# A two-layer trunk: the first block transposes x itself and scales each unit's result by the norm's roots

### Which function is being tuned?

```python
D_MODEL, BATCH, SEQ, DEPTH = 1024, 1, 2048, 2

def rmsnorm(x, g):
    xf = x.astype(jnp.float32)
    y = xf * lax.rsqrt(jnp.mean(xf * xf, axis=-1, keepdims=True) + RMS_EPS)
    return (y * g.astype(jnp.float32)).astype(x.dtype)

def even_layer(x, norm_g, w_in, conv_w, pool_w, pool_scale, w_out):
    h = rmsnorm(x, norm_g)
    xa, bg, cg, gate_a, u, gate_b = split_cols(h @ w_in, EVEN_SIZES)   # six parts of 512
    ya = short_conv_mixer(xa, bg, cg, conv_w) * jax.nn.silu(gate_a)     # bg * conv3(cg * xa)
    yb = pool_mixer(u, pool_w, pool_scale) * jax.nn.silu(gate_b)        # windows 2, 4, 8, 16
    return x + jnp.concatenate([ya, yb], axis=-1) @ w_out

def odd_layer(x, norm_g, w_in, i_bias, f_bias, sinks, w_out):
    h = rmsnorm(x, norm_g)
    (cq, ck, cv, gate_c, dq, dk, dv, di, df, do, gate_d) = split_cols(h @ w_in, ODD_SIZES)
    att = sliding_window_attention(...)   # blocks of 128 see themselves and the block before them
    mem = mlstm(...)                      # chunks, with a state C, n, m that starts at zero
    yc = att * jax.nn.silu(gate_c)
    yd = mem * jax.nn.sigmoid(do) * jax.nn.silu(gate_d)
    return x + jnp.concatenate([yc, yd], axis=-1) @ w_out

def reference(x, ...):
    x = even_layer(x, ...)
    x = odd_layer(x, ...)
    return rmsnorm(x, final_norm)
```

### What does the change do?

In the first block only: tiles of x are transposed as loaded, ScalarE multiplies by the norm's weight (one value per partition) as it moves them from PSUM, and the roots are left out there. The roots are put on a diagonal, TensorE spreads them over all partitions by one product with a square of ones, ScalarE copies that row out of PSUM, and VectorE multiplies each of the 24 units of the input projection by it in PSUM before anything reads the unit. The weight comes in as eight rows and is turned by TensorE, in place of a broadcast load; x's loads and the first halves' are in another order; GpSimd makes the roots after its eighth split; five memsets go to VectorE. Where the history is empty (the first chunk of the memory, the first block of the attention), its products, masks and sums are left out.

```diff
-WARM, WARM_GAPS = 18, (4, 4)
-POOL_SETUP = 50
...
+WARM, WARM_GAP = 9, 5
+POOL_SETUP = 45
...
+        weight_rows, weight_col = res[0:KT, 2, 0:P], work[:, 2704:2704 + KT]
+        row_scale = work[:, 2816:2816 + TB]
+        root_diag, ones_square = proj[:, 3584:3584 + TB], proj[:, 2640:2640 + P]
...
             load_first_x(0)
             load_first_x(1)
-            sp.dma_start(gain[:, :], even_norm[0].partition_broadcast(P)).then_inc(s_gain, 16)
             stage_half(0)
+            load_first_x(2)
             stage_half(1)
-            load_first_x(2)
+            load_first_x(3)
             stage_half(2)
-            load_first_x(3)
             stage_half(3)
             stage_half(4)
...
-            for t in (wg[:, :, :].bitcast(F32), q_plain[:, :, :], q_inter[:, :, :],
-                      k_hist[:, :], v_att[:, :, :, :].bitcast(F32), state[:, :, :], conv_hist[:, :, :], pool_hist[:, :, :],
-                      carry_m[:, :], carry_b[:, :], work[:, 3328:3840]):
+            for t in (k_hist[:, :], state[:, :, :], conv_hist[:, :, :], pool_hist[:, :, :], carry_m[:, :], carry_b[:, :]):
                 step(g.memset(t, 0.0))
+            step(g.memset(ones_square, 1.0))
             step(g.memset(ones[:, :, :, :], 1.0))
-            step(g.memset(first[:, :], MASKED))
...
-            first_root(0)
-            first_root(1)
-            split(0)
-            split(1)
-            first_root(2)
-            split(2)
-            first_root(3)
-            split(3)
+            for i in range(TT):
+                split(i)
             step(g.memset(corr[:, :, :], 1.0))
             sync()
...
             for i in range(TT, HALVES):
                 split(i)
+                if i == 2 * TT - 1:
+                    for tt in range(TT):
+                        first_root(tt)
...
+            def raw_transposes(tt):
+
+                pe.wait_ge(s_x[tt], 16)
+                for hb in range(2):
+                    for q in range(4):
+                        k = 4 * hb + q
+                        last = t.transpose(banks[4 + 2 * (tt % 2) + hb][:, q * P:(q + 1) * P],
+                                           xin[:, tt, k * P:(k + 1) * P], ident[:, :])
+                    last.then_inc(s_xt, 1)
+
             keep_warm(WARM)
-            transposes(0, 0, 4)
-            keep_warm(WARM_GAPS[0])
-            transposes(1, 1, 4)
-            keep_warm(WARM_GAPS[1])
+            raw_transposes(0)
+            pe.wait_ge(s_gain, 16)
+            t.transpose(banks[1][:, 0:KT], weight_rows, ident[0:KT, 0:KT]).then_inc(s_weight_col, 1)
+            raw_transposes(1)
+            keep_warm(WARM_GAP)
+            pe.wait_ge(s_hlo, 2)
+            raw_transposes(2)
...
-                                elif (j, h) == (0, 1):
-                                    pe.wait_ge(s_hlo, 2)
-                                    transposes(2, 2, 4)
-                                elif (j, h) == (1, 0):
-                                    transposes(3, 3, 4)
+                                elif (j, h) == (0, 0):
+                                    raw_transposes(3)
...
                             pe.wait_ge(s_odd_twelve, (b - SPLIT_OUT) * 4)
+                        if opening and (c, j) == (1, 3):
+                            pe.wait_ge(s_row, 2)
                         chan(U_CONV + 4 * c + j, banks[4 * (c % 2) + j])
+                        if opening and (c, j) == (0, 3):
+                            pe.wait_ge(s_pool, POOL_SETUP)
+                            pe.wait_ge(s_xs, TT)
+                            t.matmul(banks[7], ones_square, root_diag, start=True, stop=True).then_inc(s_row, 1)
...
-                        t.matmul(dst, decay_w[:, h, :], v_mem[:, c, h, :], start=h < 2, stop=False, skip_group_check=True)
-                    for h in range(MH):
+                        t.matmul(dst, decay_w[:, h, :], v_mem[:, c, h, :], start=h < 2, stop=not (b or c), skip_group_check=True)
+                    for h in range(MH if b or c else 0):
                         r = slice(64 * (h % 2), 64 * (h % 2) + 64)
...
-                        qs, ks = q_att[g][:, j, sbk * P:(sbk + 1) * P], slice(sbk * P, (sbk + 2) * P)
+                        own = P if b == 0 and sbk == 0 else 0
+                        dst = pair_b[:, j // 2, 256 * (j % 2) + own:256 * (j % 2) + 256]
+                        qs, ks = q_att[g][:, j, sbk * P:(sbk + 1) * P], slice(sbk * P + own, (sbk + 2) * P)
                         t.matmul(dst, qs, k_hh[g][:, ks], start=True, stop=False)
                         last = t.matmul(dst, qs, k_ll[g][:, ks], start=False, stop=True)
...
-                    for i, values in enumerate((v_att[:, sbk + 1, g, :], step_of[sbk][:, g, :])):
+                    both = (v_att[:, sbk + 1, g, :], step_of[sbk][:, g, :])[:1 if b == 0 and sbk == 0 else 2]
+                    for i, values in enumerate(both):
                         for part in (p_hi, p_lo):
                             last = t.matmul(banks[2 + p % 2], values, part[:, i, :],
-                                            start=i == 0 and part is p_hi, stop=i == 1 and part is p_lo)
+                                            start=i == 0 and part is p_hi, stop=i == len(both) - 1 and part is p_lo)
...
-            for i, (tt, hf) in enumerate(ACT_SQUARES):
-                act.wait_ge(s_x[tt], 16)
-                last = i == len(ACT_SQUARES) - 1
-                square(i if i else None, 0, xin, tt, hf, opening=True, steps=1 + 2 * TT - len(ACT_SQUARES) if last else 1)
-                if i in (1, 2):
-                    evacuate(i - 1, i - 1, 4)
-            evacuate(TT - 2, TT - 2, 4)
-            evacuate(TT - 1, TT - 1, 4)
+            def evacuate_raw(tt):
+
+                for hb in range(2):
+                    act.wait_ge(s_xt, 2 * tt + hb + 1)
+                    for q in range(4):
+                        k = 4 * hb + q
+                        last = a.activation(h_hi[:, k, tt * P:(tt + 1) * P], banks[4 + 2 * (tt % 2) + hb][:, q * P:(q + 1) * P],
+                                            ACT.Copy, scale=weight_col[:, k:k + 1])
+                    last.then_inc(s_hhi, 1)
+
+            act.dma_start(weight_rows, even_norm[0].rearrange("(k p) -> k p", p=P)).then_inc(s_gain, 16)
+            act.wait_ge(s_weight_col, 1)
+            a.activation(weight_col, banks[1][:, 0:KT], ACT.Copy).then_inc(s_weight_col, 1)
+            act.wait_ge(s_weight_col, 2)
+            for tt in range(TT):
+                evacuate_raw(tt)
+            for i in range(2 * TT):
+                act.wait_ge(s_x[i // 2], 16)
+                square(i if i else None, 0, xin, i // 2, i % 2, opening=True)
             load_gain(TT, odd_norm[0])
             for dst, src in consts:
                 act.dma_start(dst, src, allow_slow_non_contiguous=True).then_inc(s_const, 16)
             act.wait_ge(s_pool, POOL_SETUP)
+            act.wait_ge(s_vset, VEC_ZEROS)
+            act.wait_ge(s_row, 1)
+            a.activation(row_scale, banks[7], ACT.Copy).then_inc(s_row, 1)
+
+            def wait_level(b, u):
+
+                if opening_block(b):
+                    act.wait_ge(s_level, u + 1)
+                else:
+                    wait_unit(act, b, u)
+
             def body(b, closing):
                 sq = b * 24 + 8
 
                 for c in range(4):
-                    wait_unit(act, b, U_CONV + 4 * c)
+                    wait_level(b, U_CONV + 4 * c)
                     if c >= 2:
                         act.wait_ge(s_ye, b * 8 + c - 1)
                     a.activation(conv_c[c % 2], banks[4 * (c % 2)], ACT.Copy).then_inc(s_conv_c, 1)
-                    wait_unit(act, b, U_CONV + 4 * c + 3)
+                    wait_level(b, U_CONV + 4 * c + 3)
                     a.activation(conv_t[c % 2], banks[4 * (c % 2) + 3], ACT.Tanh, scale=0.5).then_inc(s_conv_t, 1)
 
                 for g in range(GROUPS):
...
+            def split_raw(tt):
+
+                for hb in range(2):
+                    dve.wait_ge(s_hhi, 2 * tt + hb + 1)
+                    for q in range(4):
+                        k, ts = 4 * hb + q, slice(tt * P, (tt + 1) * P)
+                        last = v.scalar_tensor_tensor(h_lo[:, k, ts], banks[4 + 2 * (tt % 2) + hb][:, q * P:(q + 1) * P],
+                                                      weight_col[:, k:k + 1], h_hi[:, k, ts].bitcast(F32),
+                                                      ALU.mult, ALU.subtract)
+                    last.then_inc(s_hlo, 1)
+
+            def first_sum(tt):
+                dve.wait_ge(s_sq, 2 * tt + 2)
+                v.tensor_scalar(rs[:, tt, 0:1], sums[:, 0, tt, 0:1], sums[:, 0, tt, 1:2], EPS, ALU.add, ALU.add).then_inc(s_first_sum, 1)
+
+            def root_on_diagonal(tt):
                 dve.wait_ge(s_root, tt + 1)
+                v.tensor_scalar(root_diag[:, tt * P:(tt + 1) * P], ident[:, :], rs[:, tt, 0:1], None, ALU.mult).then_inc(s_xs, 1)
+
```

(83 more changed lines are left out.)

### Where does the old version spend its time?

One profiled execution on the slowest core, in us unless ns is written; L12 is line 12 of the kernel. 1 busy time (PEld: TensorE's weight loads), 2 busy tenths in 40 slices (PEclk: granted clock), 3 DMA queues, 4 the chain that ended last, 5 costly groups with the idle time before them and its releaser, 6 DMA issues.

```text
span 1627.0 us, 21482 instructions
## 1 busy us (share of the span) xinstructions
PE 1608.5 (99%) x8048; PEld 1331.7 (82%) x8048; DVE 961.0 (59%) x1604; ACT 499.9 (31%) x1220; POOL 508.1 (31%) x575
## 2 busy tenths in 40 slices
PE   8999999999999999999999999999999999999998
PEld 7888788888888888887888888888888888788886
DVE  3847336895543772778752376367784247446867
ACT  2011224462200133455420122345441012244632
POOL 9777675567345313333340001000043000100001
PEclk9999999999999999999999999999999999999999
DMA  9987698668888887775895577654498658654358
GB/s 302 338 292 269 216 304 254 212 208 282 306 294 296 321 304 252 250 258 197 336 336 194 194 241 285 202 167 141 143 385 297 193 187 302 251 189 142 136 180 311
DMA packets 184472, 405.51 MB, mean 249 GB/s; under 512 B 34704, under 2 KB 86416, under 8 KB 184368
## 3 DMA queue, kind: packets, MB, share of 16 engines
q1 hardware_dynamic: 162544, 379.90, 67.2%
q10 hardware_dynamic: 21824, 24.23, 4.7%
HBM read 309.64 MB, written 94.44 MB: 248 GB/s over the span
## 4 chain that ended last, share of the span: by engine, by line
PE 88%; DVE 5%; DMA 3%; ACT 2%; POOL 1%; issue 1%; ACTq 0%; SPq 0%; POOLq 0%; DVEq 0%
PE bank L824 13%; PE bank L826 13%; PE bank L825 13%; PE pair_a L824 5%; PE pair_c L824 5%; PE pair_a L825 5%; PE pair_a L826 5%; PE pair_b L824 5%; PE pair_c L825 4%; PE pair_c L826 4%; PE pair_b L826 4%; PE pair_b L825 4%; PE pair_a L1217 2%; DMA slot<-split_weights 1%; PE pair_b L1188 1%; PE pair_b L1189 1%
## 5 line engine op out<-in xcount | busy, mean ns | idle before, releaser
L824 PE MATMUL bank<-h_hi,slot 128*128 128x512 f32 (+1 forms) x976 | 377.7, 387 | 2.4 <-DVE proj L2251 1.1
L826 PE MATMUL bank<-h_hi,slot 128*128 128x512 f32 (+1 forms) x976 | 376.7, 386 | 0.0
L825 PE MATMUL bank<-h_lo,slot 128*128 128x512 f32 (+1 forms) x976 | 376.7, 386 | 0.0
L824 PEld LDWEIGHTS bank<-h_hi,slot 128*128 128x128 f32 x976 | 183.4, 188 | 39.3 <-DVE proj L2251 1.5
L826 PEld LDWEIGHTS bank<-h_hi,slot 128*128 128x128 f32 x976 | 183.3, 188 | 37.3
L825 PEld LDWEIGHTS bank<-h_lo,slot 128*128 128x128 f32 x976 | 183.4, 188 | 35.9
L671 POOL TENSOR_TENSOR slot<-stages,slot 128x512 fp32r<-128x512 f32 x132 | 186.7, 1414 | 11.0
L642 POOL TENSOR_TENSOR rs<-sums,small 128x1 f32<-128x1 f32 x43 | 15.2, 354 | 539.3 <-ACT proj L1380 325.6
L669 POOL TENSOR_SCALAR slot<-stages 128x512 fp32r<-128x512 f32 x132 | 94.8, 718 | 95.3 <-issue 93.8
L824 PE MATMUL pair_a<-h_hi,slot 128*128 128x512 f32 x256 | 99.7, 390 | 0.6 <-DMA slot<-split_weights 0.6
L825 PE MATMUL pair_a<-h_lo,slot 128*128 128x512 f32 x256 | 99.6, 389 | 0.0
(11 more groups left out here) (476 smaller groups left out, 3437.2 us busy)
## 6 DMA issues: line engine op xcount, KB each, us to landing
slot<-split_weights SPq DMA_DIRECT2D x356, 512.0 KB, 4.3
split_weights<-slot SPq DMA_DIRECT2D x132, 512.0 KB, 4.5
slot<-combined_weights SPq DMA_DIRECT2D x76, 512.0 KB, 5.2
stages<-in_even_w_in SPq DMA_DIRECT2D x48, 256.0 KB, 4.1
stages<-in_odd_w_in SPq DMA_DIRECT2D x36, 256.0 KB, 4.1
stages<-in_even_w_out SPq DMA_DIRECT2D x32, 256.0 KB, 4.2
combined_weights<-keys SPq DMA_DIRECT2D x16, 512.0 KB, 4.4
combined_weights<-stages SPq DMA_DIRECT2D x32, 256.0 KB, 3.3
```

The costliest lines, as they stand in the source:

```text
L824: t.matmul(dst, l_hi, r_hi, start=start, stop=False)
L825: t.matmul(dst, l_hi, r_lo, start=False, stop=False)
L826: return t.matmul(dst, l_lo, r_hi, start=False, stop=stop)
```

### How long did it take before?

| what | before |
|---|---|
| median of 3 runs | 1627.4 us (1627.33 to 1628.58) |
| the profiled execution | 1628.75 us, span 1627.0 us |
| TensorE busy | 1608.5 us (99% of the span) |
| VectorE, ScalarE, GpSimd busy | 961.0, 499.9, 508.1 us |
| granted TensorE clock over the run | 0.999 |
| the chain that ended last | TensorE 88%, VectorE 5%, DMA 3%, ScalarE 2%, GpSimd 1% |

### What did the forecast say?

TensorE was taken to bound the kernel; group 2's start 7 to 11 us late against 61.50, less 2 for the history, with lost clock or pool-group waits possibly adding, gave 1635 us, range 1630 to 1641.

### Did it help?

Run time went up by 0.74%.

The changed kernel takes 1639.63 us (median of 5 runs, 1638.39 to 1643.08) against 1628.58 us for the kernel before (5 runs, 1627.33 to 1629.41). The ratio is 1.0074, with a 95% interval from 1.0058 to 1.0089: slower by about 12 us by the ratio, and by 11.05 us between these two medians. The forecast was 1635 us, with a range of 1630 to 1641.

What follows compares the result with a forecast made beforehand.

Steps and rivals of the forecast that it cites:

- The opening: First 70 us: first split at about 7 us, not 9.49; first pass's last half two to four us earlier than 21.19.
- The product that spreads the roots: TensorE's product with the square of ones in the first block: forecast to cost about 1 us.
- The roots behind the eighth split: GpSimd's eighth split ends at 24 to 27 us, roots and diagonals at 26 to 29.5; constants issued 6 to 9 us later.
- Group 0's own growth: VectorE's group 0 gets four PSUM multiplies at 0.67 us and a ScalarE turn: 3 to 4 us more.
- The wait: TensorE, ready near 59 us, stands about 11 us for group 0's banks, which VectorE finishes at 68 to 73 us.
- The low clock: Some lost TensorE clock may add to the lateness; no size given.
- The pool groups: Extra waits in the pool groups may add to the lateness; no size given.
- The empty history: Leaving out the empty history's work saves an estimated 2 us or so of matmuls.
- The way to a faster kernel: Constants land early enough that group 0 is done before TensorE asks; opening's and history's gains stand, about 1623 us.
- 2 us of slack: Before the change, VectorE finishes group 0 at about 59.5 us and TensorE needs its banks at 61.50: only 2 us.

### Why was the prediction right?

**The main cause.** The change made the kernel 12 us slower (ratio 1.0074, 1.0058 to 1.0089) mainly because VectorE finishes the convolution's group 0 at 66.6 us, 7.3 us after TensorE, which needs its PSUM banks, has ended group 1. VectorE is late because the constants are. Their issue still waits for the roots to be used, and the roots now come behind GpSimd's eighth split: issue at 28.5 us in place of 20.8, VectorE's first use of a constant at 47.6 us in place of 41.0. With the constants issued ahead of that wait and the eight tables made before them, all multiplies kept, the changed kernel took 1629.2 us (1.0012, 1.0001 to 1.0022). With nothing but the constants' issue held back in the kernel before, to 28.2 us (first use at 49.8 us), that kernel took 1635.1 us (1.0042, 1.0027 to 1.0058). The multiplies in PSUM come second: with them cut to one column and the constants late, the changed kernel took 1633.5 us (1.0040, 1.0024 to 1.0056), and 1.5 us of that gain come from constants that landed earlier in that run.

**The opening would be shorter: right.** The forecast had the first split at about 7 us without the gain's load ahead of it; it started at 6.3 us (9.5 before). Three loads, not the four that were counted, had stood ahead of it (two tiles of x and the gain), and no run parts the gain's load from the new order of the others. The last half of the first pass started at 18.5 us in place of 21.2 (forecast: two to four us earlier), and TensorE started unit 2 at 25.7 us in place of 28.6. The product that spreads the roots cost about 0.9 us (forecast: about 1), so TensorE asked for group 2's banks 2.0 us earlier.

**The roots behind the eighth split: right.** That split ended at 25.7 us (forecast 24 to 27), the four roots took 2.1 us, the diagonals ended at 28.4 us (forecast 26 to 29.5), and the constants went out 7.6 us later (forecast 6 to 9).

**Group 0's own growth was mis-sized.** The forecast added 3 to 4 us for four multiplies and a turn of ScalarE, on tables of about 10 us. The multiplies took 0.69 to 0.70 us each, as read from a product with a PSUM operand before, and the turn 0.66 us; but from its start to its end group 0 grew only from 8.6 to 10.0 us, and the tables shrank from 9.9 to 9.0 us. Other operations got shorter: the conversion to `y_hi` went from 1.40 to 0.43 us, a copy of two columns from 0.77 to 0.17 us. In these runs such terms were not fixed prices: with the multiplies cut to one column, group 0 still took 9.9 us, since a copy of two columns then took 1.14 us and two multiply-adds 2.82 us in place of 1.77.

**The wait was forecast at about 11 us and was 7.2 us.** Group 0 was to be finished at 68 to 73 us and was at 66.6 us, 3.9 us ahead of the middle. Its own growth of 1.3 us in place of 3.5 accounts for 2.2 us of that, the shorter tables for 0.9 us, and VectorE's start, 6.7 us later where the middle of the forecast was 7.5, for 0.8 us.

**The low clock was named but not priced.** Behind the wait of 7.2 us the granted clock was 0.50, the lower of the two levels (1.2 GHz in place of 2.4), and twelve matmuls started 0.43 us apart (0.59 us behind the first) in place of 0.23. By the end of group 2 the changed kernel's lateness had grown by 2.7 us, from 5.4 to 8.1. The Trainium skill, TensorE: Matmul & The Clock Gate (What's actually happening), has idling lower the clock and work raise it again; the traces agree: 0.50 behind the wait of 7.2 us, 1.00 again from 72 us on.

**The pool groups were named but not priced, and were the largest miss.** At the even layer's end VectorE makes two multiplies for each pool group, with ScalarE's turns behind them, and TensorE waited 3.4 us for the last group's gate (0.36 us before), again with a stretch at the low clock. Between the end of group 2 and the residual sums the changed kernel fell back by 4.6 us (its lateness went from 8.1 to 12.7 us). With the constants early, cutting the multiplies to one column took the ratio from 1.0012 to 0.9991, about 3.4 us: the wait fell to 1.5 us, and the clock stayed at 1.00.

**The empty history was mis-sized.** Forecast at 2 us, it gave 0.4 to 0.6 us between the residual sums and block 1's first gate: the changed kernel's lateness went from 12.7 to 12.1 us there, and the one with early constants and one-column multiplies went from 0.8 to 1.2 us ahead of the kernel before. The 2 us were an estimate from counts of matmuls, with no row of that stretch behind it. TensorE's busy time there fell by 1.4 us (276.4 to 275.0), so the count was not far off; what the forecast left out is that TensorE's idle time grew by 0.8 to 1.0 us (2.3 us before, 3.1 and 3.4 us), as in its wait for VectorE ahead of the memory's products (0.7 us before, 1.1 us in both).

So the mechanism was right and the centre too low: a wait too long by 4 us, a history too good by 1.4 us, and 7 us for clock and pool groups that had no term in the sum. That 1639.6 us lies in the forecast's range is in part luck, since the wait's excess stood in for more than half of the missing 7 us: with a wait of 11 us and the rest as measured, the time would have been near 1643 us (an estimate), outside the range.

**The way to a faster kernel** that the forecast named, constants that land early enough, was half true. It takes the large wait away, but the kernel then stands at 1629.2 us (1.0012), not at the 1623 us that was named, since the pool groups' wait remains. With the multiplies cut to one column as well, which leaves the roots out elsewhere, it took 1626.2 us (0.9991, 0.9982 to 1.0001).

### What carries over to other kernels?

When work is moved, look for what is issued behind it on the same queue: here loads that need nothing from the norm sat behind a wait for it, and 7.6 us of lateness met 2 us of slack. Count the slack at the next hand-over of a buffer, not the busy shares, and make tables that need no load before the wait for loads. A wait of TensorE should be priced with the stretch behind it, as the granted clock shows it, and extra operations on the engine that hands PSUM back should be priced at each hand-over where it was already the last (a wait of 0.36 us before the change became 3.4 us).

### What did the runs show of the hardware?

- The clock behind waits: after TensorE's waits of 7.2, 5.6, 4.9 and 3.4 us the matmuls started 0.43 us apart, with a granted clock of 0.50 to 0.60 in the stretches there; around a wait of 1.5 us at the pool gate it was 1.00 throughout. In one place it was low behind a shorter wait than 3.4 us: with the constants early it was 0.57 from 286 to 290 us, behind a wait of 1.7 us among the memory's small products, where TensorE had been busy for 2.3 of the 4 us ahead. The time at the low level was not the same for equal waits: behind the wait of 3.4 us at the pool gate the matmuls were 0.43 us apart for about 3 us in the changed kernel and for about 5 us with the constants early.
- Issuing one small load on ScalarE's queue, the pool scale (2 KB in single elements), took 5.53 us before, 4.25 us with the change, 7.08 us when delayed in the kernel before, and 1.48 us when issued at 25.6 us. In that last case all constants had landed within 13.4 us of the first one's issue; before, VectorE's first use of one came 19.7 us after it. What sets it was not tried.
- VectorE's small copies of two columns took 0.15 to 1.25 us. In the run with the multiplies cut, the one that began at 55.30 us ended at 56.44 us, with GpSimd's subtraction of a weight half (55.13 to 56.42 us). The Trainium skill, GPSIMD Engine Reference (Specifications), has GpSimd share its SBUF interfaces with VectorE, in contention with VectorE instructions in a 2-port mode or with two SBUF inputs; that pair of rows agrees with a hold of this kind, and no run took GpSimd's work away to test it.
